# Wider packets for three of five weight matrices, expert value rows requested earlier, and two moves in the opening's order

### What is the reference?

```python
def decoder_layer(x, shift_prev, wkv0, conv_buf, ssm0, lp, chunked):
    mix, st = time_mix(x, shift_prev, wkv0, conv_buf, ssm0, lp, chunked)
    x1 = layer_norm(DN_ALPHA * x + mix, lp['ln1_g'], lp['ln1_b'])
    ff = peer_ffn(x1, lp['peer_wq'], lp['peer_subkeys'], lp['peer_u'], lp['peer_v'])
    x2 = layer_norm(DN_ALPHA * x1 + ff, lp['ln2_g'], lp['ln2_b'])
    return x2, st
...
def time_mix(h, shift_prev, wkv0, conv_buf, ssm0, lp, chunked):
    p = h @ lp['w_in']
    p_rw = p[..., :RW_COLS]
    p_gd = p[..., RW_COLS:RW_COLS + GD_COLS]
    gates = jax.nn.sigmoid(p[..., RW_COLS + GD_COLS:])
    ya, shift_new, wkv = rwkv_branch(p_rw, shift_prev, wkv0, lp)
    yb, conv_new, ssm = gdn_branch(p_gd, conv_buf, ssm0, lp, chunked)
    ya = ya.astype(h.dtype) @ lp['w_branch_a']
    yb = yb.astype(h.dtype) @ lp['w_branch_b']
    merged = gates[..., :D_MODEL] * ya + gates[..., D_MODEL:] * yb
    return merged @ lp['w_out'], (shift_new, wkv, conv_new, ssm)
...
def peer_ffn(x, wq, subkeys, u_tab, v_tab):
...
    q = (t @ wq).astype(F32).reshape(T, PEER_HEADS, 2, PEER_HALF)
    s = jnp.einsum('thpc,hpnc->thpn', q, subkeys.astype(F32))
...
        hpre = jnp.einsum('tkd,td->tk', u_tab[e_b], x_b)
        return jnp.einsum('tk,tkd->td', g_b * jax.nn.gelu(hpre, approximate=False), v_tab[e_b])
```

### What was edited?

Gate, branch and `w_out` slabs become 256 rows by 1024 columns (packets of 4 KB; the query slabs stay at 2 KB), so that four slabs, not two, complete a group of gates, in twice as wide pieces of PSUM, and ScalarE takes 256 columns at a time. The two sums n1 and n0 of the normalisations go ahead of the first slab. In the opening the late keys are projected behind slab 3 in place of slab 7. GpSimd requests the samples' wkv states ahead of the rows' save. The first 12 tokens' `peer_v` rows are requested at tokens 6 to 11, not 9 to 20. The events that the engines count change accordingly.

```diff
-SLABS = [("gate", g, h) for g in range(4) for h in range(2)] + [(w, g, 0) for g in range(2) for w in "ab"] + [
-    (w, g, h) for w, n in (("out", 2), ("q", 4)) for g in range(n) for h in range(2)]
-_GATES = ("half",) + ("gm",) * 4
+SLABS = [("gate", g, h) for g in range(2) for h in range(4)] + [(w, 0, h) for w in "ab" for h in range(2)] + [
+    ("out", 0, h) for h in range(4)] + [("q", g, h) for g in range(4) for h in range(2)]
+PARTS_OF = dict(gate=4, a=2, b=2, out=4, q=2)
...
 def later(at):
 
-    return at + (0.0 if at < 50.5 else 9.0 if at < 54.4 else 18.0)
+    return at + (0.0 if at < 42.7 else 9.0 if at < 54.4 else 18.0)
 
 
...
-LATE_AT = dict(k=50.6, q=63.4, v=107.0, z=123.7)
+LATE_AT = dict(k=42.7, q=63.4, v=107.0, z=123.7)
...
-SEQUENCE = [("f", i) for i in range(8)] + [("k", 0), ("k", 1), ("f", 8), ("f", 9), ("q", 0), ("q", 1)] + [("f", i) for i in range(10, 16)] + [
+SEQUENCE = [("f", i) for i in range(4)] + [("k", 0), ("k", 1)] + [("f", i) for i in range(4, 10)] + [("q", 0), ("q", 1)] + [("f", i) for i in range(10, 16)] + [
     ("keys", 0)] + [("f", i) for i in range(16, NSLAB)] + [("v", 0), ("v", 1), ("z", 0), ("z", 1)]
...
+    if kind != "q":
+        rows, cols = slice(256 * h, 256 * h + 256), slice(1024 * g, 1024 * g + 1024)
+    else:
+        rows, cols = slice(512 * h, 512 * h + 512), slice(512 * g, 512 * g + 512)
...
+            wide = kind == "f" and SLABS[i][0] != "q"
+            sp.dma_start(shaped(flat(here), [2, 1024]) if wide else here, slab_source(m, i) if kind == "f" else late_source(m, kind, i)).then_inc(arrival, 16)
...
-            for k in range(4):
-                mm = pe.matmul(ps[:, FB + ct, 0:tn], weights[:, k, ct * P:(ct + 1) * P], x[:, 4 * h + k],
-                               start=(h == 0 and k == 0), stop=(h == halves - 1 and k == 3))
-            if h < halves - 1:
+            if kind == "q":
+                for k in range(4):
+                    mm = pe.matmul(ps[:, FB + ct, 0:tn], weights[:, k, ct * P:(ct + 1) * P], x[:, 4 * h + k],
+                                   start=(h == 0 and k == 0), stop=(last and k == 3))
+            else:
+                for j in range(2):
+                    c0 = (2 * ct + j) * P
+                    for k in range(2):
+                        mm = pe.matmul(ps[:, FB + ct, j * tn:(j + 1) * tn], shaped(flat(weights), [2, 1024])[:, k, c0:c0 + P], x[:, 2 * h + k],
+                                       start=(h == 0 and j == 0 and k == 0), stop=(last and j == 1 and k == 1))
+            if not last:
                 if ct == 3:
                     mm.then_inc(F_["half"], 1)
...
-    yield slab_at(n, 0) - 0.1
+    yield front_at(n, "n1") - 0.1
...
-    yield from slab(0, x, [()] * 4)
-    yield from slab(1, x, None)
+    yield front_at(n, "n1")
+    if n == NT - 1:
+        wait("sq", 1)
+    sums("n1", blk64, d["oTr"], FB)
     yield front_at(n, "n0")
     wait("sq", 1)
-    wait("ge", 2)
-    sums("n0", ones, d["sqg"], FB)
-    yield front_at(n, "n1")
-    wait("ge", 4)
-    sums("n1", blk64, d["oTr"], FB + 2)
-    yield from slab(2, x, [[("nr0", 1)], (), [("cen", 1)], ()])
-    yield from slab(3, x, None)
+    sums("n0", ones, d["sqg"], FB + 2)
+    yield from slab(0, x, [[("cen", 1)], (), [("nr0", 1)], ()])
+    for h in range(1, 4):
+        yield from slab(h, x, None)
     yield front_at(n, "n2")
     wait("sr", 1)
-    wait("ge", 6)
+    wait("ge", 2)
     sums("n2", blk64, d["sqr"], FB)
-    yield from slab(4, x, [[("nr2", 1)], (), [("ge", 7)], [("ge", 8)]])
-    yield from slab(5, x, None)
-    yield from slab(6, x, [[("ge", 9 + ct)] for ct in range(4)])
-    yield from slab(7, x, None)
-    yield from slab(8, d["oTr"], [[("ge", 13 + ct)] for ct in range(4)], [("orw", 1)])
-    yield from slab(9, d["oTg"], [[("ya", 1)], (), [("ya", 2)], ()], [("og", 1)])
-    yield from slab(10, d["oTr"], [[("yb", 1)], (), [("yb", 2)], ()])
-    yield from slab(11, d["oTg"], [[("ya", 3)], (), [("ya", 4)], ()])
-    yield from slab(12, merged, [[("yb", 3)], (), [("yb", 4)], ()], [("mg", 2)])
-    yield from slab(13, merged, None)
-    yield from slab(14, merged, [[("res", 1)], (), [("res", 2)], ()])
-    yield from slab(15, merged, None)
+    yield from slab(4, x, [[("nr2", 1)], (), [("ge", 3)], [("ge", 4)]])
+    for h in range(1, 4):
+        yield from slab(4 + h, x, None)
+    yield from slab(8, d["oTr"], [[("ge", 5 + ct)] for ct in range(4)], [("orw", 1)])
+    yield from slab(9, d["oTr"], None)
+    yield from slab(10, d["oTg"], [[("ya", 1)], (), [("ya", 2)], ()], [("og", 1)])
+    yield from slab(11, d["oTg"], None)
+    yield from slab(12, merged, [[("yb", 1)], (), [("yb", 2)], ()], [("mg", 2)])
+    for h in range(1, 4):
+        yield from slab(12 + h, merged, None)
     yield front_at(n, "n3")
-    wait("res", 4)
+    wait("res", 2)
...
+            act.activation(d["gates"][:, 8 * g + 2 * ct:8 * g + 2 * ct + 2].rearrange("p j t -> p (j t)"), ps[:, FB + ct, 0:2 * tn], ACT.Sigmoid
+                           ).then_inc(F_["ge"], 1)
 
...
+    for v in range(2):
+        pool.dma_start(s["SR"][64 * v:64 * v + 64], a["state_rwkv_wkv"][0].rearrange("b h v k -> (b h) v k")[:, 32 * v:32 * v + 32]).then_inc(rin, 16)
     sample_rows_save(m, pool, m["srow"], m["srow2"])
     pool.wait_ge(sem("rows_saved"), 16 * 5)
...
+                once, arrival, arrived_at = slab_place(m, number)
+                weights = ring[number % SLOTS] if once is None else once
                 if ct == 0:
-                    _, arrival, arrived_at = slab_place(m, number)
                     pe.wait_ge(arrival, arrived_at)
...
+V_FIRST = [(RU, 0), (RU, 1), (RU, 2)] + [(RU + i // 2, i) for i in range(3, 12)]
...
-        j = k - LAG
-        if j >= 0:
+        for j in [i for at, i in V_FIRST if at == k] + [k - LAG] * (k - LAG >= RV):
```

More of the change, by code:

```diff
@@ L118 @@
 BATCH = 4
-SLABS = [("gate", g, h) for g in range(4) for h in range(2)] + [(w, g, 0) for g in range(2) for w in "ab"] + [
-    (w, g, h) for w, n in (("out", 2), ("q", 4)) for g in range(n) for h in range(2)]
-_GATES = ("half",) + ("gm",) * 4
+SLABS = [("gate", g, h) for g in range(2) for h in range(4)] + [(w, 0, h) for w in "ab" for h in range(2)] + [
+    ("out", 0, h) for h in range(4)] + [("q", g, h) for g in range(4) for h in range(2)]
+PARTS_OF = dict(gate=4, a=2, b=2, out=4, q=2)
+_GATES = ("half",) * 3 + ("gm",) * 4
@@ L123 @@
 _QUERY = ("half",) + ("qm",) * 4
 F_EVENTS = dict(
-    pe=_GATES + ("n0", "n1") + _GATES + ("n2",) + _GATES * 2 + ("am", "am", "bm", "bm") * 2 + ("half", "om", "om") * 2 + ("n3", "n4")
+    pe=("n1", "n0") + _GATES + ("n2",) + _GATES + ("half", "am", "am", "half", "bm", "bm") + ("half",) * 3 + ("om", "om", "n3", "n4")
     + (_QUERY + ("s",)) * 4 + ("rows",),
-    act=("zs",) + ("ge",) * 4 + ("nr0",) + ("ge",) * 4 + ("nr2",) + ("ge",) * 8 + ("squares",) * 2 + ("rt",) + (("qe",) * 4 + ("se",)) * 4
+    act=("nr0", "zs") + ("ge",) * 4 + ("nr2",) + ("ge",) * 4 + ("squares",) * 2 + ("rt",) + (("qe",) * 4 + ("se",)) * 4
@@ L128 @@
     + ("rowe", "resid") + ("part",) * 3,
[L129 to L132, removed]
+    dve=("sq", "cen", "sr", "og", "orw") + ("ya", "ya", "yb", "yb", "mg", "mg") + ("res",) * 2 + ("c1", "c1", "x1", "left", "left"))
@@ L134 @@
+RELEASED = {("gate", 3): lambda g: ("gm", 4 * g + 4), ("a", 0): lambda g: ("half", 7), ("a", 1): lambda g: ("am", 2), ("b", 0): lambda g: ("half", 8),
+            ("b", 1): lambda g: ("bm", 2), ("out", 3): lambda g: ("om", 2), ("q", 0): lambda g: ("half", 12 + g), ("q", 1): lambda g: ("qm", 4 * g + 4)}
+for _h in range(3):
+    RELEASED["gate", _h] = lambda g, h=_h: ("half", 3 * g + h + 1)
+    RELEASED["out", _h] = lambda g, h=_h: ("half", 9 + h)
 PACE, CT = 1.9, 0.45
-_SLAB_AT = [34.0 + PACE * i for i in range(2)] + [38.5 + PACE * i for i in range(2)] + [42.8 + PACE * i for i in range(4)] + [
+_SLAB_AT = [34.6 + PACE * i for i in range(4)] + [42.8 + PACE * i for i in range(4)] + [
@@ L136 @@
     50.6 + PACE * i for i in range(4)] + [58.8 + PACE * i for i in range(4)] + [70.8 + 4.4 * g + PACE * i for g in range(4) for i in range(2)]
-_F_AT = dict(zs=34.2, sq=34.1, n0=37.8, n1=37.9, nr0=38.2, cen=38.3, sr=38.6, n2=42.3, nr2=42.6, og=39.2, orw=43.2,
-             mg0=54.4, mg1=58.4, n3=66.6, c1=67.0, squares=67.2, n4=67.7, rt=68.2, x1=68.6, rows=88.4, rowe=88.8, part0=89.0, left0=89.2, part1=89.4, left1=89.6, part2=89.8, store=90.0,
+_F_AT = dict(zs=35.0, sq=34.1, n1=34.1, n0=34.2, nr0=34.5, cen=34.4, sr=34.8, n2=42.3, nr2=42.6, og=39.2, orw=43.2,
+             mg0=58.3, mg1=58.4, n3=66.6, c1=67.0, squares=67.2, n4=67.7, rt=68.2, x1=68.6, rows=88.4, rowe=88.8, part0=89.0, left0=89.2, part1=89.4, left1=89.6, part2=89.8, store=90.0,
@@ L1232, in slab_source @@
     kind, g, h = SLABS[i]
-    rows, cols = slice(512 * h, 512 * h + 512), slice(512 * g, 512 * g + 512)
+    if kind != "q":
+        rows, cols = slice(256 * h, 256 * h + 256), slice(1024 * g, 1024 * g + 1024)
+    else:
```

(45 more changed lines are left out.)

### What does the profiler show before the change?

The page is one execution under the profiler, slowest core; times in us unless marked ns, Lnnn a source line. Parts: engine busy times, 40 slices in busy tenths (PEclk is TensorE's granted clock), DMA queues, the critical chain, the costliest instruction groups (busy, mean ns, idle before and its releaser), DMA issues. The chain is left out here.

```text
span 2130.9 us, 32196 instructions
## 1 busy us (share of the span) xinstructions
PE 1614.8 (76%) x12797; PEld 960.5 (45%) x12821; DVE 1323.6 (62%) x2988; ACT 409.0 (19%) x769; POOL 1023.5 (48%) x1096
## 2 busy tenths in 40 slices
PE   7998989896978785598888655988786556656565
PEld 6887866764655552066655301666553001100000
DVE  4287188784645468875545677655457865776744
ACT  1332433241222012123401201332012001100001
POOL 0000030004645455665545566755455777777774
PEclk9999999997989986599999755999987555555555
DMA  8324386746999999999999999999999999999997
GB/s 237 83 55 134 105 207 198 228 162 237 376 366 399 399 401 409 372 374 394 399 398 401 405 407 378 380 392 398 398 401 405 385 401 407 406 407 403 406 407 285
DMA packets 270153, 714.16 MB, mean 335 GB/s; under 512 B 29179, under 2 KB 77782, under 8 KB 269098
## 3 DMA queue, kind: packets, MB, share of 16 engines
q0 software_dynamic: 152096, 554.74, 67.4%
q1 hardware_dynamic: 115256, 156.51, 21.4%
q10 hardware_dynamic: 2650, 0.85, 0.2%
HBM read 692.92 MB, written 19.17 MB: 334 GB/s over the span
## 5 line engine op out<-in xcount | busy, mean ns | idle before, releaser
L2557 DVE CUSTOM_DVE_ANT_0 arena<-arena,ps 128x1024 f32<-128x1024 f32 x520 | 634.3, 1220 | 512.2 <-PE ps L2621 334.5
L2460 POOL DMA_INDIRECT arena<-peer_u_dram,arena x520 | 501.0, 963 | 474.9 <-DVE arena L2557 380.2
L2505 POOL DMA_INDIRECT arena<-peer_v_dram,arena x520 | 492.7, 948 | 163.8 <-issue 151.7
L2621 PE MATMUL ps<-arena 48*128 48x512 bf16 x1040 | 262.7, 499 | 326.7 <-DVE arena L2557 315.5
L1303 PE MATMUL ps<-arena 128*128 128x128 f32 (+1 forms) x3072 | 416.4, 292 | 86.3 <-DMA arena<-w_in_dram 29.5
L1303 PEld LDWEIGHTS ps<-arena 128*128 128x128 f32 x3072 | 381.4, 200 | 180.0 <-issue 119.0
L2652 PE MATMUL ps<-arena 128*32 128x512 f32 x2080 | 394.8, 843 | 17.9 <-DMA arena<-peer_v_dram,arena 17.5
L2621 PEld LDWEIGHTS ps<-arena 48*128 48x128 bf16 x1040 | 53.4, 97 | 636.3 <-DVE arena L2557 556.0
L2601 ACT ACTIVATE arena<-arena 128x4 f32<-128x4 f32 x130 | 26.9, 207 | 891.7 <-DVE arena L2557 891.4
L386 PE MATMUL ps<-arena 128*128 128x260 f32 (+1 forms) x704 | 131.8, 349 | 3.8 <-ACT arena L456 3.8
L386 PEld LDWEIGHTS ps<-arena 128*128 128x128 f32 x704 | 116.5, 194 | 18.0 <-ACT arena L456 3.9
(11 more groups left out here) (377 smaller groups left out, 1783.7 us busy)
## 6 DMA issues: line engine op xcount, KB each, us to landing
arena<-w_in_dram SPq DMA_DIRECT2D x40, 1024.0 KB, 12.3
arena<-peer_wq_dram SPq DMA_DIRECT2D x32, 1024.0 KB, 15.0
arena<-w_out_dram SPq DMA_DIRECT2D x16, 1024.0 KB, 16.4
arena<-w_in_dram SPq DMA_DIRECT2D x30, 512.0 KB, 4.1
arena<-peer_u_dram,arena POOLq DMA_INDIRECT x520
arena<-peer_v_dram,arena POOLq DMA_INDIRECT x520
arena<-w_branch_a_dram SPq DMA_DIRECT2D x8, 1024.0 KB, 15.3
arena<-w_branch_b_dram SPq DMA_DIRECT2D x8, 1024.0 KB, 16.3
```

The costliest lines, as they stand in the source:

```text
L2460: pool.indirect_dma_start(m["arena"][:, at:at + D], None, m["a"]["peer_u"][0], offsets(m, k)).then_inc(m["sem"](f"e_u{k % RU // UB}"), 16)
L2505: pool.indirect_dma_start(e["V"][j % RV], None, a["peer_v"][0], offsets(m, j)).then_inc(v_in[j % RV // BATCH], 16)
L2557: dve.tensor_tensor_reduce(u, u, ps[:, 0:2, :], 1.0, 0.0, ALU.mult, ALU.add, e["hp"][:, c:c + 1]).then_inc(sem("e_h"), 1)
L2621: mm = pe.matmul(ps[:, h, :], e["pick"][r, i:i + 1].to_broadcast([3 * GROUP, P]), e["xp"][r, g % 2, :], start=True, stop=True)
```

### How fast was the old version?

| | |
|---|---|
| time, median of 3 | 2134.47 us (2129.79 to 2136.21) |
| profiled execution | 2132.7 us, span 2130.9 us |
| busy, of the span | PE 76%, PEld 45%, DVE 62%, ACT 19%, POOL 48% |
| DMA | 714.16 MB, mean 335 GB/s |
| queue of the indirect DMAs | 152096 packets, 554.74 MB |
| queue of the other loads and stores | 115256 packets, 156.51 MB |

### Did it help?

New time over old: 1.0036, so close to no change.

| | before | after |
|---|---|---|
| time, median of 15 | 2134.36 us (2128.29 to 2141.11) | 2143.74 us (2136.95 to 2147.9) |
| ratio, 95% interval | | 1.0036 [1.0026, 1.0046] |
| span of the profiled execution | 2130.9 us | 2143.6 us |
| sample rows' first transposes to the first request of `peer_u` | 256.78 to 479.20, 222.4 us | 258.08 to 495.85, 237.8 us |
| VectorE's product of token 0 to that of token 519 | 1606.8 us | 1601.3 us |

The change makes the kernel slower by 0.36%. The two lower rows, taken from the start times in the two traces, part the difference: the opening became 15.4 us longer and the running part (from token 0 to token 519) 5.5 us shorter. The rest of the 12.7 us between the spans is a start of the opening that was 1.3 us later, and some 1.5 us behind the last token.

What follows compares the result with a forecast made beforehand. TensorE was taken to set the pace in the opening, the DMA engines (share 1.03) in the running part. 2134.5 - 6 (late keys) - 5 (V rows) - 6 (packets) = 2117.5, predicted 2118 us, range 2104 to 2130.

Steps and rivals of the forecast that it cites:

- early V rows: From 500 to 560 us: twelve V rows requested by token 11 fill idle transfer of 10.6 us; half counted, 5 us.
- moved late keys: Opening: with late keys behind slab 3, TensorE no longer stands 6.5 us for their slabs; 6 us taken off.
- strongest way to a slower kernel: Opening: reordering delays VectorE's queue, TensorE waits 10 us more; packet rate unchanged, few V rows gained; 2142 us; slower 0.06.
- two sums ahead of slab 0: Opening: sending n1 and n0 ahead of slab 0 costs about as much as it saves; no term in the sum.
- 4 KB packets: Three fronts' slab streams: wider packets give back 2.7 us per front, 8 us in all; 6 us counted.
- samples' states asked for first: Opening: states coming earlier is worth little, as TensorE does not wait for VectorE's work there; no size given.

### Why was the prediction wrong: the late keys' Silu held the gates' Sigmoids, and the early V rows emptied the stream later?

The prediction was 2118 us, faster; the kernel took 2143.74 us against 2134.36, ratio 1.0036 [1.0026, 1.0046].

**The main cause is the moved late keys.** The prediction took 6 us off the opening for them, because TensorE had stood 6.5 us for their weights. Its view of the weights was right: the waits for slabs of gates, branches and keys went from 8.1 to 2.0 us. But it looked at TensorE's own queue alone. On ScalarE the Silu of the late keys, which needs VectorE's four convolutions, came to stand ahead of the four Sigmoids that empty the second gate group's PSUM. It waited 26.28 us; the Sigmoids ran at 338.27 us, though TensorE had the gates ready at 321.66, and TensorE stood 17.1 us. With the keys alone put back behind the gates' last slab (slab 7) that wait was gone, the opening (from the samples' first transposes to the first request of `peer_u`) lost 12.5 of the 15.4 us by which it had grown, and the kernel took 2132.74 us, 11.0 us less, ratio 0.9989 [0.9973, 1.0004].

**The hold was double.** The same edit shifts all work placed after 42.7 in the opening's order by 9, and with it the steps on VectorE that finish the first branch's input: they fell behind the samples' recurrence and ended at 335.4 us, not 288.0. With only the Silu moved behind the Sigmoids on ScalarE the ratio was 1.0019 [1.0007, 1.003] and TensorE still waited 11.70 us; with only the branch's steps moved ahead of the recurrence on VectorE it was 1.0026 [1.0013, 1.0039] and TensorE waited 18.68 us; with both it was 0.9983 [0.9972, 0.9993] and the wait 1.55 us. The prediction did name a late convolution ahead of the branch's work in VectorE's queue as the strongest way to a slower kernel, with 10 us and 2142 us. That was the right place, at a chance of 6%; ScalarE's queue, which waited on that same convolution, it did not name. That its time came within 2 us is in part luck: it counted 10 us more in the opening, an unchanged packet rate and few V rows gained, where the opening grew by 15.4 us, the early V rows cost some 5 and the rest of the change gave about 7 back.

The Trainium skill, PSUM — Partial Sum Buffer, section "Engine vs sequencer instructions", says that the queues of ScalarE and VectorE are strictly first in, first out. The trace agrees: the Sigmoids had their input at 321.66 us and ran at 338.27, behind the Silu, the Square that follows it and a table load.

**The two sums ahead of slab 0 were taken to cost what they save.** The runs leave their price open. In the opening the wait of TensorE on the copies of the samples' rows grew from 0.7 to 3.3 us, as ScalarE now runs the square root and Silu of the normalisation with their table loads between those copies. Yet with the keys back the opening was 225.3 us, and with the keys and the V rows back, at the same wait, 223.0 us, against 222.4 before. In the running part the sums stand where TensorE had waited 11.15 us for the first slab of tile 1's front; it waited 3.99 us there with the V rows back, and token 40 came 5.8 us earlier, counted from token 0. The prediction did not look at that wait.

**The early V rows were to bring 5 us and cost about 5.** With the V rows requested 9 tokens behind the U rows again, and nothing else changed, the kernel took 2138.22 us, 5.5 us less, ratio 1.0015 [1.0, 1.0029]. The prediction counted the idle transfer time after the first token as time to be filled. The rows filled the first part of it, but they are the same rows: once the 12 of the ring were in, the transfer engines stood at a share of 0.47 from 558 to 568 us, where VectorE, held by a recurrence step that waited for TensorE, freed no slot for U requests. Meanwhile they had delayed the requests of the U rows from token 7 on; TensorE stood 1.99 us for a product behind such a row, and its granted clock then fell from 1.00 to 0.50 for 6.8 us. Over 80 us the idle transfer time was 12.9 us, against 9.0 with the V rows late. Token 24 came 70.0 us after token 0, against 65.7 with V late and 65.7 before. The prediction saw that tokens 12 to 20 would be left with U rows alone, and for that took only half of the idle time as gain; that they would lose more than the first tokens gained it did not reckon with.

**The 4 KB packets: the size fits, the gain is not isolated.** 6 us were forecast. In the records of the running part (520 to 2100 us) a packet of 2 KB took 86.8 ns and one of 4 KB of the same queue 164.4 ns, which is 5.3% less than two of 2 KB; the queue's 2 KB and 4 KB packets took 212.9 us of the 16 engines' time before and 205.7 us after, 7.2 us less. With keys and V rows both back the kernel was 0.9968 [0.9956, 0.9979] of the one before, about 7 us, but that kernel also has the two sums and the samples' states in their new places, and in its trace a lead of 5.7 us comes at one place, the start of tile 1's front, where the sums had moved as well. No run has the 2 KB packets alone put back.

The Trainium skill, DMA: Bandwidth & Descriptors, section "Why small descriptors are slow (HBM only)", gives a fixed overhead of about 3 cycles for each packet, over 32 bytes a cycle. By that an estimate for two packets of 2 KB is 134 cycles, against 131 for one of 4 KB, 2.2% less; the measured difference is 5.3%, more than twice it, and the measurement decides.

**The samples' states asked for first** were taken as worth little, and the trace bears it out: they were requested at 259.81 us, but VectorE then waited 12.35 us for the samples' rows, to 282.06 us. No run isolates this part.

Of the difference in all, undoing the keys accounts for 0.0047 of the ratio and undoing the V rows for 0.0021, together the measured 0.0068, which takes the ratio from 1.0036 to 0.9968. The 0.32% that is left is what the packets, the two sums and the samples' states gained together.

### What carries over to other kernels?

When a job moves ahead on one engine, list every instruction that moves with it on the other engines, and for each ask what it waits for and what urgent work now stands behind it: here a Silu with 26 us of waiting got ahead of four Sigmoids of 0.4 us that empty PSUM. If two queues hold the same consumer, mending one shows little (here 1.0036 became 1.0019 or 1.0026, and 0.9983 with both); read the ready time of every input, and mend both before judging. The early rows only moved transfers in time: before such a move, look at the stretch that they leave empty, and at whether the consumer is held back by compute there. And when several parts change at once, a gain that agrees with the forecast of one part does not show that this part made it; look in the trace for the place where the time was gained.

### What did the runs show of the hardware that was not expected?

A packet of 4 KB took 164.4 ns in the kernel after, where two of 2 KB took 173.6 ns in the kernel before, in a stream whose DMA share was 1.00 to 1.03 in stretches of 100 us and more. From 0 to 480 us, where the mean share was 0.53 (before) and 0.52 (after), a packet of 2 KB took 99.1 ns (kernel before) and one of 4 KB 184.7 ns (kernel after), 6.8% less than two. The difference thus does not need a full stream.

In four traces the granted clock fell from 1.00 to 0.50 some 31 us after token 0, after TensorE had stood 1.6 to 2.0 us; in the other four it had stood 1.0 to 1.1 us, and the clock stayed at 1.00. The four residual matmuls behind it took 3.78 us where the clock was 0.50 and 1.98 us where it was 1.00.
